# Building the T5 bias table from 8 partitions instead of 128, and moving its two DMAs from the POOL queue to the SP queue

**Profile.** The page is one execution under the profiler, slowest core; times in us unless marked ns, Lnnn a source line. Parts: engine busy times, 40 slices in busy tenths (PEclk is TensorE's granted clock), DMA queues, the critical chain, the costliest instruction groups (busy, mean ns, idle before and its releaser), DMA issues.

```text
span 2236.3 us, 23914 instructions
## 1 busy us (share of the span) xinstructions
PE 2166.0 (97%) x9656; PEld 1691.4 (76%) x9656; DVE 1072.5 (48%) x1677; ACT 840.2 (38%) x1333; POOL 124.7 (6%) x121
## 2 busy tenths in 40 slices
PE   7999999999999999999998999998999998999997
PEld 5766767888888888766677888887766677888886
DVE  4443454655443444355466333337455466333336
ACT  4333232524332323333456243343433345342343
POOL 0000000000000000022001000002022002000001
PEclk9999999999999999999998999999999998999998
DMA  6211212422222322321222322231322221322221
GB/s 226 75 57 57 63 58 68 132 94 95 94 95 94 110 89 85 118 81 61 71 76 63 107 94 94 95 96 55 119 72 69 71 76 57 112 96 94 95 94 57
DMA packets 178794, 196.65 MB, mean 88 GB/s; under 512 B 6587, under 2 KB 164539, under 8 KB 178684
## 3 DMA queue, kind: packets, MB, share of 16 engines
q1 hardware_dynamic: 177120, 189.97, 26.6%
q0 software_dynamic: 1056, 4.72, 0.6%
q10 hardware_dynamic: 508, 0.43, 0.1%
HBM read 190.36 MB, written 4.75 MB: 87 GB/s over the span
## 4 chain that ended last, share of the span: by engine, by line
PE 90%; DVE 6%; ACT 3%; issue 1%; DMA 0%; ACTq 0%; DVEq 0%
PE ps L251 24%; PE ps L254 24%; PE ps L253 24%; PE ps L524 3%; PE ps L561 2%; PE ps L319 2%; PE ps L324 2%; PE ps L322 2%; PE ps L547 1%; PE ps L1291 1%; ACT H L1005 1%; PE ps L1277 1%; DVE wl L224 1%; ACT Phi L1008 1%; DVE d L952 1%
## 5 line engine op out<-in xcount | busy, mean ns | idle before, releaser
L251 PE MATMUL ps<-Phi,wh 128*128 128x512 f32 (+1 forms) x1520 | 614.3, 404 | 34.5 <-DVE Plo L1009 20.6
L254 PE MATMUL ps<-Phi,wl 128*128 128x512 f32 (+1 forms) x1520 | 588.7, 387 | 0.0
L253 PE MATMUL ps<-Plo,wh 128*128 128x512 f32 (+1 forms) x1520 | 588.4, 387 | 0.0
L224 DVE TENSOR_TENSOR wl<-stage,wh 128x1024 fp32r<-128x1024 f32 x333 | 406.3, 1222 | 160.2 <-ACT wh L223 145.4
L223 ACT ACTIVATE wh<-stage 128x1024 fp32r<-128x1024 f32 (+2 forms) x339 | 351.4, 1043 | 290.9 <-PE ps L254 278.4
L251 PE MATMUL ps<-Qhi,wh 128*128 128x512 f32 (+1 forms) x1056 | 402.1, 381 | 0.8 <-DVE Qlo L374 0.8
L253 PE MATMUL ps<-Qlo,wh 128*128 128x512 f32 (+1 forms) x1056 | 398.3, 377 | 0.0
L254 PE MATMUL ps<-Qhi,wl 128*128 128x512 f32 (+1 forms) x1056 | 398.3, 377 | 0.0
L251 PEld LDWEIGHTS ps<-Phi,wh 128*128 128x128 f32 x1520 | 291.9, 192 | 108.3 <-issue 47.6
L254 PEld LDWEIGHTS ps<-Phi,wl 128*128 128x128 f32 x1520 | 291.2, 192 | 57.6
L253 PEld LDWEIGHTS ps<-Plo,wh 128*128 128x128 f32 x1520 | 292.2, 192 | 54.5 <-issue 4.6
(11 more groups left out here) (245 smaller groups left out, 1725.0 us busy)
## 6 DMA issues: line engine op xcount, KB each, us to landing
stage<-in_w_ff SPq DMA_DIRECT2D x64, 1024.0 KB, 5.2
stage<-in_w_in SPq DMA_DIRECT2D x54, 1024.0 KB, 5.3
stage<-in_w_up SPq DMA_DIRECT2D x16, 1024.0 KB, 5.3
stage<-in_w_down SPq DMA_DIRECT2D x16, 1024.0 KB, 5.1
stage<-in_w_out SPq DMA_DIRECT2D x12, 1024.0 KB, 5.1
stage<-in_w_bg SPq DMA_DIRECT2D x4, 1024.0 KB, 5.3
x_Cb<-cneg SPq DMA_DIRECT2D x16, 256.0 KB, 5.6
vrev<-rev POOLq DMA_DIRECT2D x1, 2560.0 KB, 9.1
```

The lines of the kernel that those rows point to most:

```text
L224: t_lo = low.op(lambda e: e.tensor_tensor(lo, src, hi.bitcast(F32), ALU.subtract), st_landed[n], t_hi, w_free[i % 4], sem=s_wlo if low is ...
L251: PE.op(lambda e: e.matmul(o, hi[:, k, c], x.hi[:, kx, tok], start=first, stop=False), t_hi, t_x or x.t[kx], list(waits), signal=False)
L253: PE.op(lambda e: e.matmul(o, hi[:, k, c], x.lo[:, kx, tok], start=False, stop=False), signal=False)
L254: return PE.op(lambda e: e.matmul(o, lo[:, k, c], x.hi[:, kx, tok], start=False, stop=last), t_lo, sem=s_wpe, signal=last)
```

**Old kernel.**

| | us |
|---|---|
| median of three runs | 2238.59 |
| profiled execution, its own time | 2238.22 |
| its span in the trace | 2236.3 |
| TensorE busy | 2166.0 (97%) |
| VectorE busy | 1072.5 (48%) |
| ScalarE busy | 840.2 (38%) |
| POOL busy | 124.7 (6%) |
| mean DMA rate | 88 GB/s |

**Reference program.**

```python
l_own = jnp.einsum("bhqd,bhkd->bhqk", qc, k_own).astype(jnp.float32) * scale
l_own = l_own + bias_hb[:, t5_bucket(d_own)].astype(jnp.float32)
l_own = jnp.where(d_own >= 0, l_own, -jnp.inf)
...
p = jax.nn.softmax(jnp.concatenate([l_sel, l_own], axis=-1), axis=-1)
```

**Change tried.**

`rev` shrinks from 128 rows to 8, one per head. The widened copy of the bias values (`t5col`) and its VectorE instruction go away: the matmuls take `prm` itself as their 33 x 8 weights and no longer wait for VectorE. The first DMA now repeats each of the 8 partitions of `rev` 128 times (before: each of 128 partitions 8 times); it writes the same bytes to the same places of `vrev`. The second DMA is as it was. Both are issued from SP instead of POOL.

```diff
--- before.py
+++ after.py
@@ -463,20 +463,18 @@
 
         def t5_bias():
 
-            rev = at("rev", g0 + 68, [128, 640])
-            lhs = at("t5col", g0 + 71, [33, 128])
-            t5 = bass.AP(tensor=prm[:, :].tensor, offset=V_T5, ap=[[V_END, 33], [1, 8], [0, 16]])
-            t_l = V.op(lambda e: e.tensor_copy(lhs[:, :].rearrange("p (h c) -> p h c", h=8), t5), t_prm)
-            t = []
+            rev = at("rev", g0 + 68, [8, 640])
+            lhs = prm[0:33, V_T5:V_T5 + 8]
+            ts = []
             for b, c in ((6, 0), (7, 320)):
-                t_m = PE.op(lambda e, b=b, c=c: e.matmul(banks[b][:, 0:320], lhs[:, :], oh[:, c:c + 320], start=True,
-                                                         stop=True), t_l, t_oh, free[b])
-                t.append(V.op(lambda e, b=b, c=c: e.tensor_copy(rev[:, c:c + 320], banks[b][:, 0:320]), t_m))
-                free[b] = t[-1]
-            many = bass.AP(tensor=rev[:, :].tensor, offset=0, ap=[[640, 128], [0, 8], [1, 640]])
-            t = G.op(lambda e: e.dma_start(vrev.rearrange("h (a b) c -> (h a) b c", b=8), many), t, sem=s_c[8], inc=16)
+                t = PE.op(lambda e, b=b, c=c: e.matmul(banks[b][0:8, 0:320], lhs, oh[:, c:c + 320], start=True,
+                                                       stop=True), t_prm, t_oh, free[b])
+                t = V.op(lambda e, b=b, c=c: e.tensor_copy(rev[:, c:c + 320], banks[b][0:8, 0:320]), t)
+                free[b] = t
+            many = bass.AP(tensor=rev[:, :].tensor, offset=0, ap=[[640, 8], [0, 128], [1, 640]])
+            t = SP.op(lambda e: e.dma_start(vrev, many), t, sem=s_c[8], inc=16)
             src = bass.AP(tensor=vrev.tensor, offset=vrev.offset + 127, ap=[[639, 128], [128 * 640, 8], [1, S]])
-            return G.op(lambda e: e.dma_start(E[:, :, :], src), t, t_xread, sem=s_c[9], inc=16)
+            return SP.op(lambda e: e.dma_start(E[:, :, :], src), t, t_xread, sem=s_c[9], inc=16)
 
         t_qk = [None] * 8
```

**Estimate beforehand.** The prediction took TensorE, busy 97% of the span, as the bound. It added 32.1 us for line 493 waiting on the late slab 4 and 2.7 us of half clock to 2238.2: 2273.0 us, range 2252 to 2286.

**Outcome.** The kernel now needs 1.7% more time.

The changed kernel takes 2276.51 us (median of 4 runs, 2273.78 to 2278.55) against 2238.40 us before: ratio 1.0167, 95% interval 1.0152 to 1.0181, so 38.1 us slower. Forecast were 2273.0 us and a range of 2252 to 2286.

What follows compares the result with a forecast made beforehand.

Steps and rivals of the forecast that it cites:

- TensorE no longer stands still at 26 us: Bias-table matmuls follow line 447 without waiting: 3.0 us from the earlier start, 2.7 us from full clock, together 5.7 us.
- `rev` ready at 29.0: VectorE's copies to `rev` follow the evacuations, which end at 28.10, and are done at 29.0 (before: 30.75).
- The write: Write of `vrev` from 8 partitions: 55 GB/s, 50.3 us issue to landing, landing at 79.3; chance of 45-55 us 0.60.
- the spread of its starts: Caveat on the `cneg` rate: so short a store may be slow for this, which a long one would not repeat.
- The middle estimate: Write of `vrev` at 0.18 us per 2048-byte piece on 8 engines: 28.8 us, total 2253.8 us; chance 0.16.
- Slab 4: Load queued on SP behind the read of `E`: lands 12.0 us after the read's issue, at 91.5 instead of 52.4.
- TensorE: Line 493, waiting for ScalarE's square, goes at 93.1, 32.1 us later than before, after standing still 38 us.
- The clock after the wait: After TensorE's 38 us idle stretch, half clock costs the same 2.7 us as after the old 2.2 us one.
- Nothing afterwards gives the time back: After the late line 493, TensorE bounds what follows, so the loss of 32.1 + 2.7 us stays to the end.
- that slab 4 is late since SP holds it back: On SP's queue, slab 4 stands behind the read of `E`, which waits for the write's landing: landed at 91.5, before 52.4.
- rival 3: Write of `vrev` not narrowed, lands in 9.1 us, slab 4 in time: 2232.5 us, 5.7 us faster; chance 0.06.

Runs made afterwards that it cites:

- the early copy: Kernel before with the `t5col` copy made at program start, 128 rows of `rev`, both table DMAs on POOL: 2233.94 us, ratio 0.9981.
- both DMAs on POOL: Changed kernel, 8 neighbouring rows, with the write of `vrev` and the read of `E` put back on the POOL queue: 2260.46 us, ratio 1.0098.
- the old 128 rows on SP: Kernel before, `t5col` copy and its wait kept, with both table DMAs moved from POOL to SP: 2238.21 us, ratio 1.0000.
- the early copy on SP: Kernel before with the `t5col` copy made at program start and both table DMAs on SP, 128 rows: 2233.75 us, ratio 0.9981.
- rows four apart: Changed kernel with the 8 rows of `rev` on partitions 0, 4, 8 to 28, still on SP: 2235.59 us, ratio 0.9988.
- rows 2 apart: Changed kernel with the 8 rows of `rev` on partitions 0, 2, 4 to 14: 2249.25 us, ratio 1.0051.

**Why the prediction was right, and which of its terms were off.**

- **TensorE no longer stands still at 26 us**: as forecast. Line 470 started 0.9 us behind line 447, the next gemm at 27.38 (forecast 27.2), at the full clock; line 491 of j = 2 at 30.23 against 35.44, 5.2 us earlier, where 5.7 was forecast. TensorE in order of time, columns as in the earlier trace rows:

```profile
25.33 0.95 PE L447 MATMUL ps<-onec,accq 128*128 128x1 f32 x8
26.21 1.24 PE L470 MATMUL ps<-oh,prm 33*8 33x320 f32 x4
27.38 0.50 PE L251 MATMUL ps<-Phi,wh 128*128 128x512 f32 x1
...
30.23 1.02 PE L491 MATMUL ps<-sq,cst 128*128 128x512 f32 x2
```

- **`rev` ready at 29.0**: 29.07.
- **The write**: 51 GB/s and 82.93 - 29.08 = 53.8 us up to the next issue, where I had 55 GB/s, 50.3 and 0.2. Mis-sized by 3.3 us. I took the rate from four bins of a short store. A bin counts a piece where it starts, so the four bins leave out the time of the last piece. Packet by packet, the trace of the kernel before has the eight pieces of `cneg` taking 0.08 to 0.25 us each, and 0.34 us from the first start to the last end: 48 GB/s. The last two took 0.09 and 0.08 us and those before them up to 0.25, which fits a limit shared as in the long write. But no run moved the rows of `cneg`, so whether this limit or the spread of its starts, which the prediction named, set its rate is not shown; that it came so near is luck in that part. The middle estimate of 28.8 us from engine-time counts an engine as slow by its own doing: a piece of `cneg` held its engine for 0.18 us on the mean, a piece of the long write for 0.38 us, as there four engines shared all the time. Eight engines ran at 205 GB/s and at 51 GB/s, so their number did not set the time either. That there are eight is what the Trainium skill states in "DMA: Bandwidth & Descriptors", section "Why a DMA increments its semaphore by 16 and not by 1"; the share of 47% agrees.
- **Slab 4**: landed 11.0 us after the read's issue (forecast 12.0), at 93.9.
- **TensorE**: resumed at 95.59, 34.5 us after the 61.12 of the chain before (forecast 32.1), after a wait of 39.8 us (forecast 38).
- **The clock after the wait**: from line 491 of j = 6 to that of j = 7 it took 104.90 - 95.59 = 9.31 us, before 67.47 - 61.12 = 6.35; 3.0 us, forecast 2.7.
- **"Nothing afterwards gives the time back"** was true, but something took more. The load of `xr` was issued 38.9 us later than before (472.9, 434.0), which is 1.5 us more than 34.5 + 3.0 = 37.4. From 360 to 370 us, the place that stood at 1.00 in the kernel before, some 37 us earlier, the clock reads 0.83:

```profile
360.00:370.00 10.00, 7.75 (x30) 5.00 (x31) 6.23 (x11) 2.66 (x4) 0.00 (x0) 0.83 0.33 105
```

  This term was missing from the sum. It is the same fall that took 1.5 us from the early copy.

The sum by the trace is then 34.5 + 3.0 + 1.5 = 39.0 us, which is the difference of the two spans (2275.3 - 2236.3). The time was met to 3.5 us because the path was right (write, read of `E`, slab 4, ScalarE, line 491) and the nearest row gave nearly the rate of the long write, whatever set that row's own rate.

One step of the prediction was incomplete: that slab 4 is late since SP holds it back. SP does hold it, but without this it would have been late all the same (42.4 us to land, 22.3 us slower, with both DMAs on POOL); what a slow write does to loads on its engines was no term of the sum. Of the 38.1 us about 22 are the price of the slow write on shared engines (net of the earlier start), 6 that of sharing a queue with it, and 10 that of SP's wait in front of the read. These parts are differences between kernels in this order; in another order of steps they might split otherwise. The mechanism of rival 3 was seen with the old 128 rows on SP: a write that is quick costs nothing there.

**What to carry to other kernels.**

Read a DMA's speed off its narrow side: the same 2.62 MB went at 51 GB/s out of 8 neighbouring partitions, at 205 GB/s with the 8 rows set four partitions apart, and at 396 GB/s out of 128. The 128 rows were the better choice here: 2233.75 us with the early copy on SP, against 2235.59 us for rows four apart. A slow DMA need not be private to whoever waits for it: here it made a load on another queue take 42.4 us. Look at what else must land in that time. If an engine's in-order queue waits for a vector result that could have been made earlier, make it earlier; here that alone was the gain, and the smaller tile was not.

**What the runs showed of the hardware that was not expected.**

- A 1 MB load issued on another queue beside the slow write took 42.4 us against 5.2 us.
- With the write ahead of it on the same queue, a slab issued at 36.45 did not start even on the idle engines for some 15 us. DMA view of that kernel, 36 to 50 us, all at the pace of the write alone:

```profile
DMA packets 277, 0.71 MB, mean 51 GB/s; under 512 B 0, under 2 KB 0, under 8 KB 277
...
q1 hardware_dynamic: 277, 0.71, 46.8%
```

  The share of 46.8% is the eight engines of the write; the burst of the slab's other half shows only from about 52 us on. What held it back I did not test.
- The clock after one and the same idle stretch of some 2.1 us, in the gated linear attention, where line 728 (726 or 729 in others) waits for VectorE. The order of work there is the same in all ten kernels. In the profiled execution of five of them it fell to half (the changed kernel, the old rows on SP, both early copies, rows 2 apart), and each time it cost about 1.5 us; in the other five it stayed full. The old rows on SP reached the place only 1.3 us earlier than the kernel before, at 325.55 against 326.87, and fell, while rows 4 apart at 324.28 did not. So a shift of about 1 us can go with it; no run set this on purpose, and one profile per kernel does not show whether it is the same in every execution. Differences of 1 to 2 us between these kernels should be read with this in mind.
